# Memory splits, rotary rotation and memory statistics in another order, and the output product's strips in three PSUM banks

## The chip, the cores and the metric

The kernel runs on the 8 cores of one Trainium2 chip. Every core does the same program on its own 256 of the 2048 positions (with 64 positions before them as a halo) and reads all weights itself; the cores do not talk to one another. The metric is the device time of the slowest core, in microseconds. Each core has TensorE (PE, matrix products into the eight banks of PSUM), VectorE (DVE), ScalarE (ACT), GpSimd (POOL) and SyncE (SP, which issues nearly all DMAs). Engines wait for one another on semaphores.

## The reference: what is computed

One layer of a streaming encoder block over `x` (2048 x 1024) and 256 memory tokens `mem`:

```python
h = rms_norm(x, attn_norm_g)
q_a, k_a, v_a, z_b, q_m = split(h @ w_in)
o_a = swa_sink_attention(rope(q_a), rope(k_a), v_a, sinks)      # window of two chunks of 64
o_b = spatial_gating(gelu(z_b), ln_g, ln_b, w_s, b_s)
k_m, v_m = split(rms_norm(mem, mem_norm_g) @ w_mem_kv)
o_m = memory_cross_attention(q_m, k_m, v_m)
gates = sigmoid(h @ w_gate + b_gate)                            # three gates of 1024 channels
merged = gates[0] * (o_a @ wb_a) + gates[1] * (o_b @ wb_b) + gates[2] * (o_m @ wb_m)
x = x + merged @ w_out
x = x + square(relu(rms_norm(x, ffn_norm_g) @ w_ff1)) @ w_ff2
return rms_norm(x, final_norm_g)
```

## The kernel before, in words

Every product is done in three passes on numbers split in a high and a low part: high x high, high x low, low x high. A weight strip (128 x 1024 numbers) is loaded by SP into one of four RAW buffers, ACT writes its high part W_hi (`split_hi`, L560), DVE subtracts to get the low part W_lo (`split_lo`, L805), and PE may then use the strip. W_hi and W_lo have four buffers too. Strip `s` is number `s` in one long list: four projection strips are done together first, then strips 4 to 11 of the projection (5 is the values, 8 and 9 the gating values by token, 10 and 11 the memory queries), strips 12 to 15 of the memory keys and values (12 and 13 by token, into bank 5; 14 and 15 into bank 6), 24 gate strips (16 to 39), 8 of the branch product, 8 of the output product, and 64 of the feed-forward part. SP loads strip `s` once `split_lo` of strip `s - 4` is done; ACT splits strip `s` once PE is done with strip `s - 4`; DVE splits it right behind ACT, in a fixed place of its own program.

There is no scheduler: the order on each engine is the order in which the code of that engine is written. The loop over the gates (`for g in range(GATES)`) exists on PE, ACT and DVE, and a list of `if g == ...` lines puts the other work between gate strips. A slot `g` of ACT and DVE follows PE's strip `g`, so it runs while PE is in strip `g + 1`. DVE in slot `g` evicts the strip from PSUM (`evict`, L863), ACT turns it into a gate.

The parts that the change touches:

- **Memory splits.** The memory tokens are split like a weight: `mem_hi` on ACT and `mem_low` on DVE, eight tiles of 128 x 256 each, into M. Strip 12 (`by_token`, L268) reads tiles 0 to 3, strip 13 reads tiles 4 to 7, and PE waits tile by tile (`mem_ready`).
- **Rotation.** ACT makes SIN and COS from the angles (with a table load), `scale_angles` on DVE multiplies both by the norm factor, `turn_keys` rotates the keys (three operations of 128 x 320) and `turn_queries(0)`, `(1)`, `(2)` the queries (three of 128 x 1024). The first window's scores (`swa_scores(0)`, at gate `ATTEND` = 2 of PE) wait for `q_ready`, which `turn_queries(2)` raises.
- **Memory statistics.** The mean square of the memory tokens: ACT squares them (`mem_squares`), DVE adds them up in three folds (`mem_fold`, L847), PE sums over partitions (`token_stat`, L285), ACT scales (`mean_square`), POOL takes the power -0.5, DVE spreads it in rows (`rows_of`, L810), PE transposes (`spread`, L274), ACT copies the result (`mem_rstd_bc`, raising `mem_rstd_ready`), and DVE uses it to evict the memory keys and values (`evict_keys`, `evict_values`). They are wanted by `mem_scores(0)` at gate 14.
- **Output product.** Strips OUT0 to OUT0 + 7 are done side by side (high and low part of the activations in one 512-column matmul, L463, and a 256-column one, L464). Strip `m` went into bank `m % 2`; ACT copies the second half of the bank, DVE adds the first (`out_summed`, L1161), and PE may start strip `m` once `out_summed` of strip `m - 2` is there.

## Time and profile before

| | |
|---|---|
| median of 3 runs | 382.72 us (382.55 to 397.11) |
| the profiled execution: time, and span of its slowest core | 382.73 us, 380.9 us |
| spans of its 8 cores | 377.5 to 380.9 us |
| mean granted TensorE clock of its cores | 0.991 to 0.998 |
| PE busy | 368.0 us, 97% of the span, 2369 matmuls |
| DVE busy | 269.9 us, 71% |
| ACT busy | 212.2 us, 56% |
| chain that ended last | PE 80%, DMA 5%, DVE 5%, ACT 3% |
| DMA | 68.85 MB, mean 181 GB/s |

A share of busy time of 97% says that there is little idle time on PE to be had at all. The span runs from the first to the last instruction of a core; the time of an execution is some microseconds more. A timeline row gives the start of an instruction, its duration, its engine and line, what it writes and reads, and in brackets how long its engine was idle before it and what ended that. Durations overlap a little with the next instruction of the same engine, so the distance from one start to the next is what an instruction takes of its engine.

### The profile page before, as it was taken

To read this page: it belongs to the slowest core of one execution; us is meant where nothing else is said; L and a number is where in the kernel's file an instruction comes from. 1 tells how busy PE (TensorE), PEld (TensorE's weight loads), DVE (VectorE), ACT (ScalarE), POOL (GpSimd) and SP (SyncE) were. 2 spreads that over 40 slices of the span, in tenths; PEclk is the share of its full clock that TensorE was granted. 3 is DMA by queue.
4 is the path that set the end of the run, shared out by engine and by line. 5 is a ranking of instruction groups with operands and counts; after the bars stand their busy time and mean duration, and the time that the engine had idled before them with its cause. 6 is when DMAs were issued, how large, how long until landed. Compare 5 with 4: busy or idle time off the path is not lost.

```text
span 380.9 us, 6069 instructions; the slowest of 8 cores (377.5 to 380.9 us)
## 1 busy us (share of the span) xinstructions
PE 368.0 (97%) x2369; PEld 330.2 (87%) x2369; DVE 269.9 (71%) x407; ACT 212.2 (56%) x366; POOL 24.9 (7%) x37
## 2 busy tenths in 40 slices
PE   7999988999999999999999999999999999999992
PEld 6999988999989999997888888888888888888882
DVE  2885698589877675899988765488545874388653
ACT  4872885476647754343657863465435653365531
POOL 0050000000200000652000000000000000000000
PEclk9999999899999999999999999999999999999998
DMA  7999766354535555445585566455763557535502
GB/s 192 308 260 272 249 180 182 123 194 126 163 110 165 167 158 162 131 158 167 178 261 175 202 226 195 148 184 200 227 210 119 190 195 237 206 122 205 172 2 110
DMA packets 19500, 68.85 MB, mean 181 GB/s; under 512 B 2256, under 2 KB 2384, under 8 KB 19472
## 3 DMA queue, kind: packets, MB, share of 16 engines
q1 hardware_dynamic: 19008, 67.51, 56.5%
q0 software_dynamic: 320, 0.69, 0.7%
q8 instruction: 19, 0.31, 0.3%
q10 hardware_dynamic: 144, 0.26, 0.2%
q14 instruction: 9, 0.07, 0.1%
HBM read 66.72 MB, written 1.05 MB: 178 GB/s over the span
## 4 chain that ended last, share of the span: by engine, by line
PE 80%; DMA 5%; DVE 5%; issue 3%; ACT 3%; POOL 3%; POOLq 0%; SPq 0%; ACTq 0%; DVEq 0%
PE PS L463 19%; PE PS L464 9%; PE PS L231 8%; PE PS L534 7%; PE PS L532 7%; PE PS L533 7%; PE PS L232 7%; PE PS L233 7%; DMA RAW<-weights 3%; DMA XW<-xw 2%; POOL z_raw L1272 1%; PE PS L274 1%; DVE W_lo L805 1%; POOL z_raw L1270 1%; ACT W_hi L560 1%
## 5 line engine op out<-in xcount | busy, mean ns | idle before, releaser
L805 DVE TENSOR_TENSOR W_lo<-RAW,W_hi 128x1024 fp32r<-128x1024 f32 x116 | 144.7, 1248 | 38.1 <-ACT W_hi L560 37.8
L560 ACT ACTIVATE W_hi<-RAW 128x1024 fp32r<-128x1024 f32 x116 | 122.4, 1057 | 85.0 <-PE PS L534 42.9
L463 PE MATMUL PS<-H,W_hi 128*128 128x512 f32 x256 | 90.5, 398 | 0.0
L464 PE MATMUL PS<-H,W_lo 128*128 128x256 f32 x256 | 71.9, 281 | 0.0
L231 PE MATMUL PS<-H,W_hi 128*128 128x256 f32 (+1 forms) x240 | 70.5, 294 | 0.0
L232 PE MATMUL PS<-H,W_hi 128*128 128x256 f32 (+1 forms) x240 | 68.6, 286 | 0.0
L233 PE MATMUL PS<-H,W_lo 128*128 128x256 f32 (+1 forms) x240 | 68.5, 285 | 0.0
L463 PEld LDWEIGHTS PS<-H,W_hi 128*128 128x128 f32 x256 | 48.1, 188 | 11.8
L231 PEld LDWEIGHTS PS<-H,W_hi 128*128 128x128 f32 x240 | 46.5, 194 | 3.0 <-issue 2.6
L464 PEld LDWEIGHTS PS<-H,W_lo 128*128 128x128 f32 x256 | 48.4, 189 | 0.1
L232 PEld LDWEIGHTS PS<-H,W_hi 128*128 128x128 f32 x240 | 46.5, 194 | 0.0
L233 PEld LDWEIGHTS PS<-H,W_lo 128*128 128x128 f32 x240 | 46.5, 194 | 0.0
L1178 DVE TENSOR_TENSOR XW<-PS,XW 128x256 f32<-128x256 f32 x32 | 13.6, 424 | 24.8 <-ACT XW L767 24.8
L767 ACT ACTIVATE XW<-PS 128x256 f32<-128x256 f32 x32 | 12.3, 384 | 31.5 <-PE PS L464 31.4
L533 PE MATMUL PS<-W_lo,M 128*128 128x512 f32 x64 | 24.9, 389 | 0.0
L533 PE MATMUL PS<-W_lo,O_hi 128*128 128x512 f32 x64 | 24.9, 389 | 0.0
L532 PE MATMUL PS<-W_hi,O_hi 128*128 128x512 f32 x64 | 24.9, 389 | 0.0
L534 PE MATMUL PS<-W_hi,M 128*128 128x512 f32 x64 | 24.9, 389 | 0.0
L532 PE MATMUL PS<-W_hi,M 128*128 128x512 f32 x64 | 24.9, 389 | 0.0
L534 PE MATMUL PS<-W_hi,O_lo 128*128 128x512 f32 x64 | 24.9, 389 | 0.0
L463 PE MATMUL PS<-M,W_hi 128*128 128x512 f32 x64 | 23.1, 403 | 0.6 <-DVE W_lo L805 0.4
L1240 POOL TENSOR_TENSOR st<-st,mh 128x1 f32<-128x1 f32 (+2 forms) x6 | 5.1, 852 | 239.3 <-DVE st L1217 201.5
(188 smaller groups left out, 610.2 us busy)
## 6 DMA issues: line engine op xcount, KB each, us to landing
RAW<-weights SPq DMA_DIRECT2D x116, 512.0 KB, 4.4
XW<-xw SPq DMA_DIRECT2D x7, 416.0 KB, 9.1
mem_x<-memT SPq DMA_DIRECT2D x2, 512.0 KB, 10.9
yT<-G SPq DMA_DIRECT2D x3, 256.0 KB, 2.4
C<-small SPq DMA_DIRECT2D x1, 640.0 KB, 4.5
XW<-XW POOLq DMA_DIRECT2D x4, 128.0 KB, 9.7
mem_x<-gfin SPq DMA_DIRECT2D x1, 512.0 KB, 7.6
XW<-xw SPq DMA_DIRECT2D x1, 448.0 KB, 3.5
```

Of the source, the lines that this page charges most:

```text
L231: pe.matmul(out, wh, hi, start=start, stop=False, skip_group_check=shared)
L232: pe.matmul(out, wh, lo, start=False, stop=False, skip_group_check=shared)
L233: return pe.matmul(out, wl, hi, start=False, stop=stop, skip_group_check=shared)
L463: pe.matmul(out, wh, src[:, k, :, :].rearrange("p v t -> p (v t)"), start=start, stop=False)
L464: return pe.matmul(out[:, 0:T], wl, src[:, k, 0, :], start=False, stop=stop)
L532: pe.matmul(acc(half, t), hi[:, tokens], wh[:, cols], start=begin, stop=False)
L533: pe.matmul(acc(half, t), hi[:, tokens], wl[:, cols], start=False, stop=False)
L534: last = pe.matmul(acc(half, t), lo[:, tokens], wh[:, cols], start=False, stop=end)
L560: act.activation(W_hi[s % W_SLOTS][:], RAW[s % RAW_SLOTS][:], ACT.Copy).then_inc(sig["w_hi"], 1)
L767: act.activation(low_side[i % 2], bank((i + 2) % 3, T, T), ACT.Copy).then_inc(sig["low_side"], 1)
L805: dve.tensor_tensor(lo[:], raw, f32(hi[:]), ALU.subtract).then_inc(sig["w_lo"], 1)
L1178: dve.tensor_tensor(summed[i % 2], bank((i + 2) % 3, T), low_side[i % 2], ALU.add).then_inc(sig["ff1_evicted"], 1)
```

## The change

The same arithmetic is done; operations change their place, and some their bank and their waits. In order of time:

- ACT: `mem_hi(4)` to `(7)` and `split_hi(13)` go ahead of the three operations that make SIN and COS (they followed them).
- DVE: `mem_low(4)` to `(7)` go together, behind the split of strip 13; they came in two pairs, behind `scale_angles` and behind the split of strip 14. `scale_angles` goes behind the split of strip 15.
- DVE: `turn_keys` and the steps of `turn_queries` each go one or two slots forward (keys in slot 1 of the memory strips, steps 0 and 1 in slots 2 and 3, step 2 in gate slot 0). The three folds of the memory statistics, which were in memory slots 0 and 1, go into gate slots 1 and 2.
- The rest of the statistics moves three gates back on every engine: the sum on PE from gate 1 to 4, the scaling on ACT from slot 0 to 3, the rows on DVE from slot 1 to 4, the transposes on PE from 3 to 6, the copy on ACT from slot 2 to 5. Both use bank 7 in place of bank 4. The wait for `mem_rstd_ready` goes from the first window's transposes (gate 5) to its product with the values (gate 7), which writes bank 7. `evict_keys` goes from slot 6 to 8, `evict_values` from 8 to 10.
- The output product's strips go into banks 0, 1, 3, 0, 1, 3, ... and strip `m` waits for `out_summed` of strip `m - 3`; strip 2 waits for the seventh `term_ready`, the last reader of bank 3.

DVE's order shows the first of these. Before, from the split of memory tiles 0 to 3 on (M is the split memory, SIN and COS the angles, G at 1024 columns the first fold of the squares; W_lo1 is strip 13, W_lo2 strip 14, W_lo3 strip 15):

```order
L816 SCALAR_TENSOR_TENSOR M<-mem_x,XW,M 128x256 x4
L942 TENSOR_SCALAR st<-st 128x2
L805 TENSOR_TENSOR W_lo1<-RAW1,W_hi1 128x1024
L888 TENSOR_TENSOR SIN<-SIN,x_rstd_bc 128x320
L889 TENSOR_TENSOR COS<-COS,x_rstd_bc 128x320
L816 SCALAR_TENSOR_TENSOR M<-mem_x,XW,M 128x256 x2
L805 TENSOR_TENSOR W_lo2<-RAW2,W_hi2 128x1024
L816 SCALAR_TENSOR_TENSOR M<-mem_x,XW,M 128x256 x2
L805 TENSOR_TENSOR W_lo3<-RAW3,W_hi3 128x1024
L847 TENSOR_TENSOR G<-G 128x1024
```

and now:

```order
L820 SCALAR_TENSOR_TENSOR M<-mem_x,XW,M 128x256 x4
L946 TENSOR_SCALAR st<-st 128x2
L809 TENSOR_TENSOR W_lo1<-RAW1,W_hi1 128x1024
L820 SCALAR_TENSOR_TENSOR M<-mem_x,XW,M 128x256 x4
L809 TENSOR_TENSOR W_lo2<-RAW2,W_hi2 128x1024
L809 TENSOR_TENSOR W_lo3<-RAW3,W_hi3 128x1024
L892 TENSOR_TENSOR SIN<-SIN,x_rstd_bc 128x320
L893 TENSOR_TENSOR COS<-COS,x_rstd_bc 128x320
L809 TENSOR_TENSOR W_lo0<-RAW0,W_hi0 128x1024
```

The four memory tiles stand in one row ahead of strip 14's split; the angles are behind strip 15's split, and the first fold is gone from here.

What follows on DVE up to the third query step, before (G is a fold, k_rot and k_raw the keys, XW<-XW the queries, XW<-PS an eviction of a gate strip):

```order
L847 TENSOR_TENSOR G<-G 128x256
L805 TENSOR_TENSOR W_lo1<-RAW1,W_hi1 128x1024
L894 TENSOR_TENSOR k_rot<-k_rot,SIN 128x320
L895 TENSOR_TENSOR k_raw<-k_raw,COS 128x320
L897 TENSOR_TENSOR k_rot<-k_rot,k_raw 128x320
L805 TENSOR_TENSOR W_lo2<-RAW2,W_hi2 128x1024
L903 TENSOR_TENSOR XW<-XW,SIN 128x4x256
L863 TENSOR_TENSOR XW<-PS,x_rstd_bc 128x256
L905 TENSOR_TENSOR XW<-XW,COS 128x4x256
L805 TENSOR_TENSOR W_lo3<-RAW3,W_hi3 128x1024
L863 TENSOR_TENSOR XW<-PS,x_rstd_bc 128x256
L908 TENSOR_TENSOR XW<-XW 128x4x4x64
```

and now, up to the first fold:

```order
L898 TENSOR_TENSOR k_rot<-k_rot,SIN 128x320
L899 TENSOR_TENSOR k_raw<-k_raw,COS 128x320
L901 TENSOR_TENSOR k_rot<-k_rot,k_raw 128x320
L809 TENSOR_TENSOR W_lo1<-RAW1,W_hi1 128x1024
L907 TENSOR_TENSOR XW<-XW,SIN 128x4x256
L809 TENSOR_TENSOR W_lo2<-RAW2,W_hi2 128x1024
L909 TENSOR_TENSOR XW<-XW,COS 128x4x256
L867 TENSOR_TENSOR XW<-PS,x_rstd_bc 128x256
L912 TENSOR_TENSOR XW<-XW 128x4x4x64
L809 TENSOR_TENSOR W_lo3<-RAW3,W_hi3 128x1024
L867 TENSOR_TENSOR XW<-PS,x_rstd_bc 128x256
L851 TENSOR_TENSOR G<-G 128x1024
```

The third query step now follows the first gate's eviction and no longer the second's, and the first fold, which stood ahead of all of this, is behind the second gate's eviction.

The diff:

```diff
@@ -173,6 +173,9 @@
         def place(h):
             return 2 * (h % 2) + h // 2
 
+        def out_bank(m, n=512, o=0):
+            return bank((0, 1, 3)[m % 3], n, o)
+
         def acc(half, t):
             return bank(4 + 2 * half + t)
 
@@ -350,8 +353,6 @@
 
             def swa_turn(n):
                 pe.wait_ge(sig["p_ready"], (n + 1))
-                if n == 0:
-                    pe.wait_ge(sig["mem_rstd_ready"], 1)
                 for c in range(4):
                     last = turn(bank(4)[:, c * P:(c + 1) * P], probs[n % 2][:, c * P:(c + 1) * P])
                 last.then_inc(sig["turned"], 1)
@@ -360,6 +361,7 @@
                 pe.wait_ge(sig["probsT_copied"], n + 1)
                 if n == 0:
                     pe.wait_ge(sig["v_copied"], 1)
+                    pe.wait_ge(sig["mem_rstd_ready"], 1)
                 pe.wait_ge(sig["o_ready"], n)
                 for kv in range(2):
                     last = pe.matmul(bank(7)[CH * kv:CH * kv + CH, 0:256], v_tok[:, n * P + CH * kv:n * P + CH * kv + CH],
@@ -416,14 +418,13 @@
                 for n in range(NCH):
                     if g == 3 * n + ATTEND:
                         swa_scores(n)
-                if g == 1:
+                if g == 4:
                     pe.wait_ge(sig["mem_sum"], 3)
-                    pe.wait_ge(sig["act_evicted"], 5)
-                    token_stat(mem_sq, bank(4), (0, P), sig["mem_stat"])
-                if g == 3:
+                    token_stat(mem_sq, bank(7), (0, P), sig["mem_stat"])
+                if g == 6:
                     pe.wait_ge(sig["mem_rows_ready"], 1)
                     pe.wait_ge(sig["mem_ms"], 1)
-                    spread(mem_rows, bank(4), (0, P), sig["mem_spread"])
+                    spread(mem_rows, bank(7), (0, P), sig["mem_spread"])
                 if g == 14 + ATTEND:
                     sgu()
                 for t in range(NT):
@@ -485,8 +486,11 @@
             pe.wait_ge(sig["dve_evicted"], dve_evictions(GATE0 + GATES - 1))
             strip_pair(OUT0, (bank(0), bank(1)), merged, sig["merged_ready"], 2)
             for m in range(2, OUT):
-                pe.wait_ge(sig["out_summed"], m - 1)
-                strip_by_side(OUT0 + m, bank(m % 2), merged)
+                if m == 2:
+                    pe.wait_ge(sig["term_ready"], BRANCH - 1)
+                else:
+                    pe.wait_ge(sig["out_summed"], m - 2)
+                strip_by_side(OUT0 + m, out_bank(m), merged)
 
             def ff1_bank(i):
                 return bank((i + 2) % 3)
@@ -627,14 +631,14 @@
             for k in range(4):
                 mem_hi(k)
             split_hi(12)
+            for k in range(4, KC):
+                mem_hi(k)
+            split_hi(13)
             act.wait_ge(sig["angle"], 1)
             act.activation(SIN[:], ang[:], ACT.Sin, scale=col(C_SIGN)).then_inc(sig["trig"], 1)
             act.activation(turns[:], ang[:], ACT.Abs).then_inc(sig["trig"], 1)
             act.wait_ge(sig["trig"], 2)
             act.activation(COS[:], turns[:], ACT.Sin, bias=col(C_HALFPI), scale=-1.0).then_inc(sig["trig"], 1)
-            split_hi(13)
-            for k in range(4, KC):
-                mem_hi(k)
             split_hi(14)
             evict_qm(0)
             for j in range(2):
@@ -720,12 +724,12 @@
                         swa_exps(n + 1) if n + 1 < NCH else mem_exps(0)
                     if g == 3 * n + 4 + ATTEND:
                         swa_o(n)
-                if g == 0:
+                if g == 3:
                     act.wait_ge(sig["mem_stat"], 1)
-                    mean_square(bank(4, MT), ST_MEM_MS, MT, sig["mem_ms"])
-                if g == 2:
+                    mean_square(bank(7, MT), ST_MEM_MS, MT, sig["mem_ms"])
+                if g == 5:
                     act.wait_ge(sig["mem_spread"], 1)
-                    act.activation(mem_rstd_bc[:], bank(4, MEM), ACT.Copy).then_inc(sig["mem_rstd_ready"], 1)
+                    act.activation(mem_rstd_bc[:], bank(7, MEM), ACT.Copy).then_inc(sig["mem_rstd_ready"], 1)
                 if g == 3 + ATTEND:
                     gelu_tanh()
                 if g == 14 + ATTEND:
@@ -752,7 +756,7 @@
                 act.wait_ge(sig["strip_done"], OUT0 + m + 1)
                 if m >= 2:
                     act.wait_ge(sig["out_summed"], m - 1)
-                act.activation(low_side[m % 2], bank(m % 2, T, T), ACT.Copy).then_inc(sig["out_low"], 1)
+                act.activation(low_side[m % 2], out_bank(m, T, T), ACT.Copy).then_inc(sig["out_low"], 1)
                 act.wait_ge(sig["x1_ready"], m + 1)
                 act.activation(F[:, m, 0, :], x1[:, t], ACT.Copy, scale=col(C_GFFN + m)).then_inc(sig["hf_hi"], 1)
                 split_hi(OUT0 + m + W_SLOTS)
@@ -948,21 +952,16 @@
                     for k in range(4):
                         mem_low(k)
                 if s == QM_S:
-                    scale_angles()
-                if s in (QM_S, QM_S + 1):
-                    for k in range(4 + 2 * (s - QM_S), 6 + 2 * (s - QM_S)):
+                    for k in range(4, KC):
                         mem_low(k)
             for j in range(MEM_STRIPS):
                 split_lo(MEM0 + j + LO_AHEAD)
                 if j == 0:
-                    mem_fold(0)
+                    scale_angles()
                 if j == 1:
-                    mem_fold(1)
-                    mem_fold(2)
-                if j == 2:
                     turn_keys()
-                if j == 3:
-                    turn_queries(0)
+                if j >= 2:
+                    turn_queries(j - 2)
 
             def evict_values():
                 dve.wait_ge(sig["strip_done"], MEM0 + 2)
@@ -1086,13 +1085,18 @@
                         if n + 1 < NCH:
                             swa_tail(n + 1)
                         low(0, 4, n * CH, CH, n)
-                if g < 2:
-                    turn_queries(g + 1)
+                if g == 0:
+                    turn_queries(2)
                 if g == 1:
+                    mem_fold(0)
+                if g == 2:
+                    mem_fold(1)
+                    mem_fold(2)
+                if g == 4:
                     rows_of(mem_rows, ST_MEM_RSTD, MT, sig["mem_rstd"], sig["mem_rows_ready"])
-                if g == 6:
+                if g == 8:
                     evict_keys()
-                if g == 8:
+                if g == 10:
                     evict_values()
                 if g == 1 + ATTEND:
                     gelu_argument()
@@ -1158,7 +1162,7 @@
             for m in range(OUT):
                 t = slice(m * T, (m + 1) * T)
                 dve.wait_ge(sig["out_low"], m + 1)
-                dve.tensor_tensor(x1[:, t], bank(m % 2, T), low_side[m % 2], ALU.add).then_inc(sig["out_summed"], 1)
+                dve.tensor_tensor(x1[:, t], out_bank(m, T), low_side[m % 2], ALU.add).then_inc(sig["out_summed"], 1)
                 dve.wait_ge(sig["out_summed"], m + 1)
                 dve.tensor_tensor(x1[:, t], x1[:, t], x_at(m, HALO), ALU.add).then_inc(sig["x1_ready"], 1)
                 dve.wait_ge(sig["x1_ready"], m + 1)
```

## Rows read from the trace of the kernel before

**Rows 1.** the spans of the cores and their granted TensorE clock.
```profile
core 5: 380.9 us, clock 0.992
core 6: 380.0 us, clock 0.997
core 7: 379.7 us, clock 0.996
```

**Rows 2.** timeline of PE, core 5: start, us, work, xcount [idle before, releaser].
```profile
48.38 0.28 PE L270 MATMUL PS<-W_hi,M 128*128 128x256 f32 x1
49.90 0.36 PE L268 MATMUL PS<-W_hi,M 128*128 128x256 f32 x1 [1.24 <-DVE M L816]
...
51.73 0.38 PE L268 MATMUL PS<-W_hi,M 128*128 128x256 f32 x1 [0.17 <-DVE M L816]
...
67.12 1.06 PE L348 MATMUL PS<-k_rot,XW 64*128 64x128 f32 x8 [1.74 <-DVE XW L908]
...
78.73 0.72 PE L348 MATMUL PS<-k_rot,XW 64*128 64x128 f32 x8
```

**Rows 3.** waits of PE, core 7: us in total, times, longest.
```profile
PE PS L268 <- DVE M L816: 0.9, 2, 0.7
```

**Rows 4.** timeline of PE, core 6.
```profile
50.39 0.36 PE L268 MATMUL PS<-W_hi,M 128*128 128x256 f32 x1 [1.30 <-DVE M L816]
```

**Rows 5.** stretch of core 5: us, PE busy, clock, DMA share, GB/s.
```profile
65.00:71.00 6.00, 4.26 (x26) 0.72 0.51 171
...
208.00:240.00 32.00, 32.00 (x158) 1.00 0.64 207
```

**Rows 6.** timeline of PE, core 0.
```profile
66.42 0.71 PE L348 MATMUL PS<-k_rot,XW 64*128 64x128 f32 x8 [1.74 <-DVE XW L908]
...
76.54 0.72 PE L348 MATMUL PS<-k_rot,XW 64*128 64x128 f32 x8
```

**Rows 7.** timeline of ACT, core 5.
```profile
43.52 1.28 ACT L631 ACT_TABLE_LOAD   x1
...
46.25 1.04 ACT L560 ACTIVATE W_hi<-RAW 128x1024 fp32r<-128x1024 f32 x1
47.20 1.70 ACT L569 ACTIVATE M<-mem_x,XW 128x256 fp32r<-128x256 f32 x4
...
53.31 2.00 ACT L560 ACTIVATE W_hi<-RAW 128x1024 fp32r<-128x1024 f32 x2
```

**Rows 8.** timeline of DVE, core 5, 44 to 70 us.
```profile
44.85 1.67 DVE L816 SCALAR_TENSOR_TENSOR M<-mem_x,XW,M 128x256 fp32r<-128x256 f32 x4
...
52.14 1.23 DVE L805 TENSOR_TENSOR W_lo<-RAW,W_hi 128x1024 fp32r<-128x1024 f32 x1
...
54.59 1.22 DVE L805 TENSOR_TENSOR W_lo<-RAW,W_hi 128x1024 fp32r<-128x1024 f32 x1
55.73 1.22 DVE L847 TENSOR_TENSOR G<-G 128x512 f32<-128x512 f32 x2
...
57.99 0.48 DVE L894 TENSOR_TENSOR k_rot<-k_rot,SIN 128x320 f32<-128x320 f32 x1
...
65.41 0.42 DVE L863 TENSOR_TENSOR XW<-PS,x_rstd_bc 128x256 f32<-128x256 f32 x1 [0.62 <-PE PS L233]
65.76 1.22 DVE L908 TENSOR_TENSOR XW<-XW 128x1024 f32<-128x1024 f32 x1
...
68.22 0.49 DVE L991 TENSOR_SCALAR PS<-PS,XW 128x256 f32<-128x256 f32 x1
...
69.67 0.16 DVE L999 TENSOR_TENSOR st<-st,XW 128x4 f32<-128x4 f32 x1
```

**Rows 9.** timeline of DVE, core 5, output product.
```profile
176.23 1.22 DVE L805 TENSOR_TENSOR W_lo<-RAW,W_hi 128x1024 fp32r<-128x1024 f32 x1
177.45 0.42 DVE L1161 TENSOR_TENSOR G<-PS,XW 128x256 f32<-128x256 f32 x1
```

**Rows 10.** timeline of PE, core 5, output product.
```profile
177.93 0.50 PE L463 MATMUL PS<-M,W_hi 128*128 128x512 f32 x1 [0.24 <-DVE G L1161]
```


## The prediction, made before the changed kernel was run

> **What bounds the kernel now.** I read the cores first, then the waits and the timeline of PE, then the timelines of DVE and ACT around each place where PE stood idle. The three slowest cores end at 380.9, 380.0 and 379.7 us [rows 1]. PE is busy nearly all the time, so only its few stops are worth anything. On core 5 there are three that the change can reach. PE stops at strip 13, for split memory tiles (1.24 us), and at the strip behind it, which is part of the same lateness (0.17) [rows 2]. It stops for 1.74 us before the first window's scores, for the rotated queries (XW, L908) [rows 2]. And it stops for 0.24 us at the third strip of the output product, for the sum that frees its bank [rows 10]. A fourth thing hangs on the second stop: on core 5 the granted clock is 0.72 on the mean from 65 to 71 us [rows 5], so for part of it PE ran at 1.2 GHz in place of 2.4. From the first scores to the second scores core 5 takes 78.73 - 67.12 = 11.61 us [rows 2]; core 0, which made the same stop of 1.74 us, takes 76.54 - 66.42 = 10.12 [rows 6]. The slow clock costs core 5 1.5 us, and it is what makes core 5 the slowest. The same stretch gives the length of a gate strip: it holds three strips, scores (0.65) and two small sets of transposes (0.9 in all), so a strip is 2.86.
>
> **Memory splits.** On ACT the table load and the SIN and COS operations took from 43.52 to 46.25, and only then came the split of strip 13 and memory tiles 4 to 7 [rows 7]. Now these two come first: tiles from 43.5, at 0.4 each, the split of 13 from 45.1 to 46.1. The rest of ACT's order behind them is as it was, so the split of strip 14 keeps its start at 48.8. DVE is done with tiles 0 to 3 at 44.85 + 1.6 = 46.45 [rows 8], takes strip 13 (a full-sized subtraction takes 1.14 from start to start, 54.59 to 55.73 [rows 8]) to 47.7, and tiles 4 to 7 to 49.3. PE wants tile 4 at 48.38 + 0.12 = 48.50 and the others 0.7 apart; they are there from 48.1 on, 0.4 apart. The stop is gone. Each stop costs some 0.16 more than its idle time (49.90 - 48.38 = 1.52, where 0.12 is the normal distance, against 1.24 idle), so core 5 gets 1.41 + 0.32 = 1.7 us, core 6 with 1.30 + 0.17 idle 1.8 [rows 4], core 7 with 0.9 idle 1.2 [rows 3]. Next late is strip 14: DVE finishes it at about 51.1, PE wants it at 48.50 + 2.86 = 51.36. That holds by 0.1 to 0.2 only.
>
> **Rotation.** The old stop followed from the order alone: the third query step stood behind the eviction of gate 1, the strip that ends where the scores begin, so eviction and step (0.35 + 1.22, 65.41 to 66.98 [rows 8]) were always waited for. Now it stands behind the eviction of gate 0, one strip earlier, and the question is whether DVE is in time. Its split of strip 15 keeps its place at 52.14 [rows 8], since ACT's does. Then: split 1.14 and SIN, COS (two operations of the size of a key step, 0.4 each from start to start) give 54.1; the split of strip 16 waits for ACT until 54.3 [rows 7] and ends 55.5; keys, three steps, 1.3 (0.48 each [rows 8]): 56.8; split 17, query step 0, split 18, query step 1 at 1.14 each: 61.4; eviction 0.35 and step 2 at 1.22: 62.9, and 0.14 more until PE starts (66.98 to 67.12). PE, without stops, is at the scores at 48.50 + 5 x 2.86 = 62.8. So 0.2 us of the 1.74 stay: a gain of 1.5. The bounds are 1.74, if nothing stays, and 0.7, if DVE is a whole split later than I add up. SP's loads wait for the same splits and move with them; strips 13 to 19 are split in the order of before and not later against PE.
>
> **Statistics.** The three folds (1.14 each for the first and for the two small ones together [rows 8]) leave a time in which DVE had waits and come into gate slots 1 and 2, in which the rotation was. Continuing DVE from 62.9: split, eviction, fold, split (3.8), the head of the first softmax (68.22 to 69.75, 1.5 [rows 8]), eviction 0.35, folds 1.14: 69.7, seen by PE at 69.8. PE starts the scores at 63.1, then two gates: 63.1 + 0.65 + 5.72 = 69.4, and gate 4 now begins with the sum over those folds. That is a new wait of 0.3, and behind it in PE's queue stand all later gates. Its bounds are 0, and 1.4 if again one split more is due. Later DVE catches up: slots 3 and 4 hold the same as before plus at most the rows, and slot 5 holds only an eviction and a split, 1.5 in a strip of 2.86. The product of the first window at gate 7 now waits for the copy of the statistics; ACT makes it in slot 5, by my sum 1 us before PE comes, so nothing. POOL's power moves with ACT's scaling, in front of nothing that is due. The key and value evictions (about 0.8 each) go to slots 8 and 10 and are wanted at gate 14: nothing.
>
> **Clock.** Where the 1.74 us stop goes down to 0.2 or 0.3, I expect no fall of the clock behind it: even the whole 1.74 us left core 0's clock alone. Core 5 gets its 1.5 us back.
>
> **Output product.** The sum of strip 0 starts at 177.45 on DVE and frees the bank at 177.87; PE starts strip 2 at 177.93 [rows 9, 10]. With the third bank it need not wait for that, but the weights of this strip are the subtraction from 176.23, done 177.45 [rows 9], so PE can start at 177.6: 0.3 gained. Bank 3's last reader, the seventh term, is long done.
>
> **Sum.** Core 5: 380.9 - 1.7 - 1.5 + 0.3 - 1.5 - 0.3 = 376.2. Core 6: 380.0 - 1.8 - 1.5 + 0.3 - 0.3 = 376.7. Core 7: 379.7 - 1.2 - 1.5 + 0.3 - 0.3 = 377.0, now the slowest. The profiled execution took 382.73 where its slowest core spanned 380.9, 1.8 more, and it agrees with the median of 382.72. So 377.0 + 1.8 = **378.8 us**, 1.0% less.
>
> **Rivals.**
> 1. *The clock falls on some core behind a leftover wait.* Cores 5 and 0 answered the same stop differently, and the slowest of eight counts. With a fall on a core that is among the slow ones: 378.8 + 1.5 = 380.3. Against it: the waits left are short. Chance 0.17.
> 2. *The wait only moves.* DVE is a split (1.1) later than my sum at the scores; PE then is later too, so at the folds only some 0.4 comes on top: 378.8 + 1.5 = 380.3, and with a fall of the clock 381.8. For it: my sum has no reserve, every DVE step stands end to end from 54.3 to 69.7. Chance 0.14.
> 3. *Slower than before.* DVE does not take the folds in: they hold PE up in full at gate 4 (2.3), the first scores still wait their 1.7, and both stops are followed by slow clock (1.5 each): 378.8 + 2.0 + 1.5 + 3.0 = 385.3. It decides once DVE is more than 2.2 us behind my sum at gate 1; for it speaks only that idle DVE time is gone there. Chance 0.05.
> 4. *The rotating banks cost the clock.* PE changes banks strip by strip and stands short times between them, and the clock keeps falling back to 1.2 GHz through the output product: its six single strips, 8 pairs of 0.35 each, take twice their 2.8 us, 378.8 + 16.9 = 395.7. Against it: the feed-forward strips already go through three banks in turn, at a granted clock of 1.00 from 208 to 240 us [rows 5]. Chance 0.01. The Trainium skill, "TensorE: Matmul & The Clock Gate", section "A second HAM failure mode: psum-queue depth-cycling", describes this for a kernel that cycles through banks each iteration; by that rule the result would be this rival's, and the trace does not bear it out for the strips shown.
> 5. *Better than forecast*: nothing stays of either wait, and core 7 loses its early delays too, 377.2 or less. Chance 0.08.
>
> **Numbers.** The forecast itself (377.3 to 380.0) has 0.55. The range that leaves out no more than 2 in 10 takes in the first rival and most of the second: 377.2 to 381.5. Two per cent, about what a measurement of this kernel can tell from no change, is 7.65 us: faster by that much (under 375.1) would need more than all the stops shown, 0.02; slower by that much (over 390.4) needs rival 4 or something unseen, 0.02; within 2% 0.96.
>
> **What would show it.** In the changed profile PE has no stop at strips 13 and 14; the stop before the first scores is 0.2 (0 to 0.7), and the clock behind it stays at 1.00 on all cores; a wait of about 0.3 for G stands before the sum at gate 4; the third output strip starts less than 0.1 late, for W_lo, not for G; no core ends later than 377.5. Wrong would be a stop at strip 14 (the margin of 0.1), a stop over 0.7 at the scores, or a wait at gate 7 for the copied statistics.

## The result and the profile after

Four executions of the changed kernel took 377.98 us on the median (377.70 to 378.21). Four of the kernel before had a median of 383.23: three took 382.55 to 383.74, the fourth was a slow one of 397.11, and the ratio compares fast executions only. It is 0.986 with a 95% interval of 0.983 to 0.989, so the gain is clear of noise and under the 2% mark. The forecast was 378.8 with a range of 377.2 to 381.5.

The cores of the profiled execution (span, and mean granted TensorE clock):

```profile
core 5: 375.6 us, clock 0.994
core 6: 376.4 us, clock 0.996
core 7: 374.5 us, clock 0.997
```

The slowest core is now core 6 with 376.4, and the execution took 378.21. Core 5 was at 380.9 and core 6 at 380.0 [rows 1]. The page of the trace gives the busy time of the engines and the chain of waits:

```profile
PE 366.3 (97%) x2369; PEld 328.5 (87%) x2369; DVE 269.8 (72%) x407; ACT 211.6 (56%) x366; POOL 25.4 (7%) x37
PE 80%; DMA 7%; DVE 4%; issue 3%; POOL 2%; ACT 1%; SPq 1%; POOLq 0%; DVEq 0%; ACTq 0%
```

PE's busy time fell only from 368.0 to 366.3 us. What was gained were stops, and slow clock behind one of them. PE on core 5 of the changed kernel, from the first memory strip to the second window's scores (line numbers are 3 or 4 higher than before):

```profile
45.62 0.36 PE L271 MATMUL PS<-W_hi,M 128*128 128x256 f32 x1 [0.16 <-DVE M L820]
...
63.26 0.71 PE L351 MATMUL PS<-k_rot,XW 64*128 64x128 f32 x8
69.90 0.60 PE L288 MATMUL PS<-one,G 128*128 128x1 f32 x4
73.86 0.71 PE L351 MATMUL PS<-k_rot,XW 64*128 64x128 f32 x8
```

The three stops of [rows 2] are gone; a bracket of 0.16 at strip 12 is what is left in this stretch. The scores are 3.86 us earlier (67.12 to 63.26), and the block of scores takes 0.71 where it took 1.06. From scores to scores it is now 73.86 - 63.26 = 10.60, where it was 11.61. DVE on the same core:

```profile
44.99 1.67 DVE L820 SCALAR_TENSOR_TENSOR M<-mem_x,XW,M 128x256 fp32r<-128x256 f32 x4
46.57 0.17 DVE L946 TENSOR_SCALAR st<-st 128x2 f32<-128x2 f32 x1
46.65 1.22 DVE L809 TENSOR_TENSOR W_lo<-RAW,W_hi 128x1024 fp32r<-128x1024 f32 x1
47.78 1.67 DVE L820 SCALAR_TENSOR_TENSOR M<-mem_x,XW,M 128x256 fp32r<-128x256 f32 x4
50.02 1.23 DVE L809 TENSOR_TENSOR W_lo<-RAW,W_hi 128x1024 fp32r<-128x1024 f32 x1 [0.57 <-ACT W_hi L564]
52.29 1.23 DVE L809 TENSOR_TENSOR W_lo<-RAW,W_hi 128x1024 fp32r<-128x1024 f32 x1 [1.04 <-ACT W_hi L564]
...
54.55 1.23 DVE L809 TENSOR_TENSOR W_lo<-RAW,W_hi 128x1024 fp32r<-128x1024 f32 x1 [0.23 <-ACT W_hi L564]
...
61.56 0.42 DVE L867 TENSOR_TENSOR XW<-PS,x_rstd_bc 128x256 f32<-128x256 f32 x1
61.90 1.22 DVE L912 TENSOR_TENSOR XW<-XW 128x1024 f32<-128x1024 f32 x1
...
64.50 1.22 DVE L851 TENSOR_TENSOR G<-G 128x1024 f32<-128x1024 f32 x1
...
68.63 1.21 DVE L851 TENSOR_TENSOR G<-G 128x512 f32<-128x512 f32 x2
```

Tiles 4 to 7 are split at 47.78, right behind strip 13. From 54.55 on, DVE of this core has no idle time until after the folds: it bounds this stretch as the forecast said. It does so on cores 2, 5 and 6; on core 7 DVE is idle for 0.73 us ahead of the first gate's eviction and in time for the scores. Two stretches of core 5 (us, busy time of PE, of its weight loads, DVE, ACT and POOL, granted clock, DMA share, GB/s):

```profile
65.00:71.00 6.00, 6.00 (x50) 5.81 (x50) 5.79 (x11) 2.92 (x12) 0.00 (x0) 1.00 0.56 175
174.00:190.00 16.00, 16.00 (x95) 14.00 (x94) 14.73 (x25) 10.29 (x19) 0.00 (x0) 1.00 0.63 205
```

The clock of 0.72 from 65 to 71 us [rows 5] is 1.00 now, and the output product with its three banks runs at 1.00 with PE busy all the time.

To compare all cores, I take distances between marks that both kernels have: the first memory strip, the first scores, the second scores, the first output strip, the first transposes behind the output product. In microseconds, before and after, for the three cores of the forecast (from the timelines of PE):

| stretch | core 5 | core 6 | core 7 |
|---|---|---|---|
| start to first memory strip | 45.62, 45.62 | 45.99, 45.89 | 45.95, 45.06 |
| to the first scores | 21.50, 17.64 | 21.63, 17.61 | 20.99, 17.37 |
| to the second scores | 11.61, 10.60 | 10.12, 10.59 | 10.11, 10.35 |
| to the output product | 92.23, 92.43 | 92.23, 92.44 | 92.23, 92.44 |
| to the transposes behind it | 35.33, 34.45 | 34.78, 34.95 | 34.80, 34.46 |
| to the end | 174.61, 174.86 | 175.25, 174.92 | 175.62, 174.82 |

The first three rows behind the start hold the change; so does the fifth, but its value jumps between two levels, 0.5 apart, from core to core in both kernels (34.8 and 35.3 before, 34.45 and 34.95 after). The statistics' sum and transposes have moved over two marks. The sum costs PE 0.45 us (its block and a slower start of the matmuls behind it), the transposes 0.21. The stretch to the first scores lost the sum; the next one gained the sum and lost the transposes, 0.24 in all; the stretch to the output product gained the transposes.

### The profile page after: what moved, and what is told of

Its sections match the earlier page's. It is cut to its first block, busy times and chain, and to the rows that moved or that the text cites. A ratio compares the mean times of both kernels' runs of the same rounds, so it can differ in the third digit from the quotient of the medians.

```text
span 376.4 us, 6068 instructions; the slowest of 8 cores (374.1 to 376.4 us)
## 1 busy us (share of the span) xinstructions
PE 366.3 (97%) x2369; PEld 328.5 (87%) x2369; DVE 269.8 (72%) x407; ACT 211.6 (56%) x366; POOL 25.4 (7%) x37
## 4 chain that ended last, share of the span: by engine, by line
PE 80%; DMA 7%; DVE 4%; issue 3%; POOL 2%; ACT 1%; SPq 1%; POOLq 0%; DVEq 0%; ACTq 0%
PE PS L464 20%; PE PS L465 10%; PE PS L234 8%; PE PS L537 7%; PE PS L536 7%; PE PS L538 7%; PE PS L235 7%; PE PS L236 7%; DMA RAW<-weights 7%; DVE W_lo L809 2%; PE PS L277 1%; SPq L204 1%; POOL z_raw L1276 1%; DVE z_raw L1135 1%; POOL z_raw L1274 1%
```

## The experiments

The questions: is the gain the sum of the parts, as the forecast added it up? What does each part give alone? Is DVE's order the reason why the stops are gone? And do the small waits that are left hide anything more? The experiments ran on four chips, and these differ in the clock that they grant. So times are compared only between kernels on one chip, and each chip is named with the time of the kernel before. Where distances in traces of two chips are set side by side, the text says so.

### On a chip whose clock is below full: before 390.20 us

**Splits alone.** ACT's `mem_hi(4)` to `(7)` and `split_hi(13)` ahead of the angles, `mem_low(4)` to `(7)` together and `scale_angles` behind the split of strip 15, as in the change; the folds and the rotation keep their slots. The part of the diff on ACT:

```diff
+            for k in range(4, KC):
+                mem_hi(k)
+            split_hi(13)
...
-            split_hi(13)
-            for k in range(4, KC):
-                mem_hi(k)
```

> The kernel before with the memory splits alone in the new order (on ACT tiles 4 to 7 and the split of strip 13 ahead of SIN and COS, on DVE tiles 4 to 7 together, the angles behind the split of strip 15, the first fold right behind them). Theory A, each stop is its own: the stops at strips 13 and 14 go (1.2 to 1.8 us by core), the 1.74 us stop at the first scores stays to 0.05, since the third query step still stands behind the eviction of gate 1, and so does the slow clock behind it on some cores; 1.2 to 1.8 less than before, 381.0 to 381.5. Theory B, the lateness of DVE only moves: the stop at the scores grows by what was gained, about 3 us, time as before, 382.7 to 383.2.

Measured: 389.58, ratio 1.000 (0.997 to 1.002). The stops at strips 13 and 14 were gone on all cores, the stop at the scores was 1.7 on all. That is neither theory: a stop had gone, the other had not grown, and nothing was gained. The stretch from the first memory strip to the scores took 20.8 to 21.6 us. One row of core 5 says why little can be read from this chip:

```profile
45.00:62.00 17.00, 17.00 (x130) 17.00 (x129) 15.28 (x24) 12.10 (x17) 0.00 (x0) 0.81 0.62 188
```

PE is granted 0.81 there (0.81 to 0.84 on all cores). At that pace the tiles come in time for the most part, also with the old splits: the next experiment keeps them, and has a stop for them on three cores only, of 0.6 us at most.

**Rotation and statistics alone.** The change without the splits and without the three banks:

```diff
-            for k in range(4, KC):
-                mem_hi(k)
-            split_hi(13)
...
-                strip_by_side(OUT0 + m, out_bank(m), merged)
+                strip_by_side(OUT0 + m, bank(m % 2), merged)
```

This diff is against the changed kernel; `mem_low` in two pairs and `scale_angles` are as before, too.

> The kernel before with the rotation and the memory statistics alone in the new order (keys and queries a slot or two earlier, folds in gate slots 1 and 2, statistics three gates later in bank 7). Theory A: the stops at strips 13 and 14 stay (1.5 us on the slow cores); PE is later by them than in the changed kernel, so DVE is in time at the scores and at the sum over the folds, both waits 0; the 1.74 and the slow clock behind it (1.5 on the cores that had it) go: slowest core 378.3, time 380.1. Theory B, the clock falls behind any stop of this size: a core still shows a stretch at 1.2 GHz behind the stop at strip 13, time 381.6 or more.

Measured: 386.68, ratio 0.991 (0.988 to 0.994): 3.5 us less, where 2.6 had been expected. The stop before the scores is gone on all cores.

**Three banks alone.**

```diff
+        def out_bank(m, n=512, o=0):
+            return bank((0, 1, 3)[m % 3], n, o)
...
-                pe.wait_ge(sig["out_summed"], m - 1)
-                strip_by_side(OUT0 + m, bank(m % 2), merged)
+                if m == 2:
+                    pe.wait_ge(sig["term_ready"], BRANCH - 1)
+                else:
+                    pe.wait_ge(sig["out_summed"], m - 2)
+                strip_by_side(OUT0 + m, out_bank(m), merged)
```

> The kernel before with the three banks of the output product alone. Theory A: the wait of 0.24 us for G before the third strip of the output product goes, what is left there is under 0.1 for W_lo, nothing else moves against the strips around it: 0.3 less, 382.4 to 382.9, not to be told from before by the time, only by the trace. Theory B (changing banks brings PE's clock down): granted clock under 1.00 in the output product, 7 us and more.

Measured in one execution: 392.4, against 388.3 to 399.1 for 26 executions of the kernel before, so no verdict on a gain of 0.3. The wait for G is gone. The granted clock from 173 to 200 us was 0.85 to 0.89, about as in the two kernels above, which keep two banks (0.86 to 0.89).

**The first fold early again**: all of the change, but the largest fold back in memory slot 0, which gives DVE 1.1 us more to do ahead of the scores.

```diff
                 if j == 0:
                     scale_angles()
+                    mem_fold(0)
...
-                if g == 1:
-                    mem_fold(0)
```

> The changed kernel with the first fold (1.14 us on DVE) put back into memory slot 0, behind the angles and ahead of the queries. If DVE's work up to the scores stands end to end, as the sum had it, it comes 0.9 to 1.1 us later there (some 0.2 is taken up by its wait for the split of strip 16): the wait at the first scores goes from 0.13 to 1.0 to 1.2 us, the wait before the sum at gate 4 goes to nothing, time 0.8 to 1.0 above the changed kernel, 378.8 to 379.0; with the clock falling behind the longer stop on a slow core up to 380.4. If DVE had idle time to spare there, the wait stays under 0.3 and the time at 378.0.

Measured: 386.60, ratio 0.991 (0.988 to 0.994). The list of PE's waits shows none at the scores. At a clock of 0.84 from 45 to 62 us on core 5 PE needs some 19.3 us from the first memory strip to the scores, in place of 17.4, and the fold disappears in that. The expected wait of 1.0 to 1.2 us was for a PE at full clock, and so this experiment does not decide what the place of the fold is worth there; the changed kernel itself did not run on this chip either. What it shows is that the margin is a matter of PE's clock as much as of DVE's order.

### On a second such chip: before 396.21 us

The whole change, the two parts again, and a version that takes away the waits which the changed kernel has left. That version has the last query step ahead of the first gate's eviction, folds 1 and 2 ahead of the first window's softmax, and in the second output strip the six products with high weights that can go ahead of the wait for its low weights:

```diff
+                if g == 0:
+                    turn_queries(2)
...
+                    mem_fold(1)
+                    mem_fold(2)
...
+                        if first == 0 and j == 1 and hi_first:
+                            pe.wait_ge(sig["w_hi"], s + j - HALVED + 1)
```

> The changed kernel itself, beside the others of this set. Theory A (the change takes away stops of PE on DVE): at a granted clock of 1.00 the stops at strips 13 and at the first scores are there to be taken away and the ratio is 0.986, as measured first. Where the granted clock is down at 0.81 between 45 and 65 us, PE itself is later there, the stop at strip 13 is covered before the change already, and only the stop at the scores and the output strip are left: 2 to 3.5 us, ratio 0.991 to 0.995. Theory B (the gain is in the clock alone): the ratio stays 0.986 with the clock down too.

> The splits alone again, beside the changed kernel on this chip. Theory A: with a granted clock of 1.00 at 45 to 54 us it gains what the stop at strips 13 and 14 costs, 1.2 to 1.8 us (ratio 0.995 to 0.997); with the clock at 0.81 there it gains nothing (1.000). Theory B, that the lateness moves on to the scores, needs a stop there of more than 1.74; the last run showed 1.7.

> Rotation and statistics alone again. Theory A: it gains the 1.74 us at the scores whatever the clock, and up to 1.5 more on cores that had slow clock behind that stop: 1.7 to 3.3 us, ratio 0.991 to 0.9955, and together with the splits alone and 0.3 for the banks it adds up to the changed kernel within 0.5 us. Theory B, the two parts need one another: the sum of the parts is 1 us or more off the whole.

> The changed kernel with three more moves: the third query step ahead of the eviction of gate 0 (0.35 us of DVE out of the way to the scores), the two small folds ahead of the first softmax head (1.5 us out of the way to the sum at gate 4), and in the output product the second strip's six high-weight products before its wait for the low part, then the six low ones. It takes away the waits that the changed trace still shows: 0.13 at the scores, 0.15 at gate 4, 0.37 at the second output strip and its restart of 0.15: 0.5 to 0.9 us less than the changed kernel, ratio 0.984 to 0.985 at full clock. If the order of the high and low products costs something at each change of width, the last gain is lost and 0.3 is left.

Measured: 393.58, 396.48, 392.83 and 393.45. Against before: -2.6, +0.3, -3.4 and -2.8; no interval is on record for these. The splits give nothing, the rotation gives it all, and the version without waits gives what the change gives. Nor do the parts add up to the whole within the 0.5 us of theory A: with 0.3 for the banks they come to -3.4. On die 0, which is the slower one here, the whole change takes 19.30 us from memory strip to scores on all four cores, the rotation alone 18.72 to 19.54: the same. That the rotation alone was 0.7 us better than the whole is not settled. One thing goes with it: from 173 to 200 us die 0 was granted 0.81 in the two kernels with three banks, whose PE never stands there, and 0.86 in the two with two banks:

```profile
173.00:200.00 27.00, 27.00 (x138) 23.99 (x137) 21.94 (x38) 15.79 (x27) 0.00 (x0) 0.81 0.63 183
```

(whole change, core 0), and splits alone, core 0:

```profile
173.00:200.00 27.00, 26.86 (x145) 23.64 (x144) 23.26 (x37) 14.24 (x25) 2.45 (x2) 0.86 0.62 190
```

It could be the 0.7 us: 138 matmuls for 145 in 27 us is, by an estimate from these two rows, up to 1.3 us. On the chip of before 390.20 the evidence is mixed. The kernel with three banks alone had 0.85 to 0.89 there; the one with the first fold early, which has three banks too, had 0.81 on cores 4 and 5 and 0.86 or 0.87 on the others; the two with two banks had 0.86 to 0.89. So three banks are not shown to lower the clock of a throttled chip, and not cleared of it either.

### On a chip with full clock: before 382.92 us

On this chip the granted clock is 1.00 from 20 to 62 us on all cores, so PE meets its stops here.

> The splits alone, a third time, for a stretch from the first memory strip to the first scores at a granted clock of 1.00. Theory A (the stop at strip 13 exists only where PE runs at its full clock in the projection ahead of it): with 1.00 at 20 to 54 us on a core, the stops at strips 13 and 14 are gone and the way from the first memory strip to the first scores is 19.8 us (the kernel before took 21.5 on cores with the stop and 19.8 on the one without), the 1.74 us stop stays, 1.5 us less than before. With the granted clock at 0.81 there the way is 21.5 as with the order of before, and nothing is gained. Theory B (these splits never mattered, the first result came from the rotation alone): 21.5 at full clock too.

Measured for the splits alone: 383.19, ratio 1.001 (0.999 to 1.003). My theory was wrong. The stops at strips 13 and 14 are gone, and the stop at the scores has grown, by 1.0 to 1.35 us on six cores. Waits of PE on core 6 (us in total, times, longest), PE's row at the scores, and the stretch behind:

```profile
PE PS L348 <- DVE XW L908: 2.9, 1, 2.9
```
```profile
66.08 1.23 PE L348 MATMUL PS<-k_rot,XW 64*128 64x128 f32 x8 [2.93 <-DVE XW L908]
```
```profile
62.00:71.00 9.00, 6.07 (x35) 5.67 (x34) 6.78 (x11) 4.05 (x14) 0.95 (x1) 0.70 0.53 172
```

DVE on the same core shows the reason:

```profile
53.65 1.22 DVE L847 TENSOR_TENSOR G<-G 128x1024 f32<-128x1024 f32 x1
54.78 1.22 DVE L805 TENSOR_TENSOR W_lo<-RAW,W_hi 128x1024 fp32r<-128x1024 f32 x1
55.92 1.21 DVE L847 TENSOR_TENSOR G<-G 128x512 f32<-128x512 f32 x2
...
64.39 0.41 DVE L863 TENSOR_TENSOR XW<-PS,x_rstd_bc 128x256 f32<-128x256 f32 x1
64.73 1.21 DVE L908 TENSOR_TENSOR XW<-XW 128x1024 f32<-128x1024 f32 x1
```

With PE some 1.8 us earlier, DVE has no idle time from 51.7 to the last query step, where it had some before (0.62 in front of the eviction [rows 8]); a gate's eviction, which followed PE at once, now comes 1.2 us late itself. That is how much the stop has grown (2.93 for 1.74). The other 1.74 is the old one: the last query step still stands behind the eviction of gate 1. The two rows with folds are 2.3 us of DVE's time in this stretch, more than the 1.2, and nothing needs their result before gate 14; so by these rows the growth would go with them. No run moves the folds alone at full clock, so their share beside that of the query steps' earlier slots is argued, not shown. From the first memory strip to the scores it took 20.7 to 21.0 on six cores, against 20.9 to 21.6 on seven cores in the trace of before, taken in another set of runs; theory B's 21.5 was not met either. What was left of the gain went behind the longer stop. Behind these stops (1.74 to 3.09 us) the clock fell on four cores and not on the others: from scores to scores it took 10.11 or 10.12 on cores 2, 3, 5 and 7, 11.6 on cores 0 and 4, 12.8 and 12.9 on cores 1 and 6.

> Rotation and statistics alone, a third time. Theory A: at a granted clock of 1.00 from 45 to 62 us the way from the first memory strip to the first scores is 17.6 + 1.6 = 19.2 us where a core has the stop at strip 13 (the statistics' sum of 0.36 is no longer in it), and 17.4 where it has not, with no wait at the scores in the first case; where the clock is 0.81, 19.3 as in the changed kernel. Theory B, that the splits' order is needed for the queries to be in time: a wait of 0.3 us or more at the scores on cores that had the stop at strip 13.

Measured for rotation and statistics alone: 380.36, ratio 0.994 (0.992 to 0.996). The stop at the scores is gone on all cores, from scores to scores it is 10.35 or 10.36 on all, and the clock there is 1.00. The stop for the memory tiles stays, on core 7:

```profile
49.34 0.36 PE L268 MATMUL PS<-W_hi,M 128*128 128x256 f32 x1 [0.87 <-DVE M L814]
...
64.32 0.72 PE L348 MATMUL PS<-k_rot,XW 64*128 64x128 f32 x8
```

It costs 1.5 to 2.0 us from memory strip to scores where it is full: 18.9 to 19.3 on cores 0, 3, 4 and 7, against 17.37 without any stop. The others have 17.6 to 18.1. That is theory A.

Means over the eight cores, in us, of four traces. The first and the last are those of the first result, the other two are of this chip; the granted clock was 1.00 in all of them up to the first scores:

| kernel | memory strip to first scores | first to second scores | sum |
|---|---|---|---|
| before | 21.15 | 10.49 | 31.64 |
| splits alone | 20.57 | 11.17 | 31.74 |
| rotation and statistics alone | 18.50 | 10.36 | 28.86 |
| whole change | 17.46 | 10.52 | 27.98 |

Alone the splits win 0.6 us ahead of the scores and lose it behind them, to slow clock. On top of the rotation they are worth 0.9: 1.0 ahead of the scores, less some 0.15 of wait at gate 4 behind them. The three banks come later and are not in these sums.

### The whole change and the version without waits, once more

> The changed kernel once more, beside the next one and the rotation alone of the last call. At full clock (granted clock 0.99 or more on every core) my theory is that the parts do not add: rotation and statistics alone gave 0.9936, the splits alone 1.001, and all of it gave 0.9859 on the first chip, so the splits with the three banks are worth 2 to 3 us on top of the rotation: ratio 0.985 to 0.988 here, about 377.5 to 378.5 us. Rival: the first chip flattered it, and the parts add after all: 0.9945 or so. On a chip that grants 0.81 between 45 and 62 us: 0.991 to 0.994, and no wait in the PE's list from the first memory strip to the scores.

> The changed kernel, and three moves that take what it still waits for: the last query eviction ahead of the gate eviction and the folds of heads 1 and 2 ahead of the first windowed head (scores wait of 0.13 to 0.2 us, sum at gate 4 0.15 us late), and the high-weight products of the second output strip ahead of its low weights (0.37 us). At full clock: 0.5 to 0.7 us less than the changed kernel in the same call, ratio lower by 0.001 to 0.002, if TensorE is what bounds each of the three places. Rival: the folds of heads 1 and 2 are only wanted later, and now push the first head's softmax back, so that the wait comes up behind gate 4: no difference or up to 0.5 us more. At 0.81 between 45 and 62 us the waits are covered: no difference.

The chip granted one die far less than the other, 0.83 against 0.99, so that the time of the kernel is the time of die 0: 421.54 before, 418.42 for the whole change, 419.08 for the version without waits. Die 1 is nearer to full clock. The spans of its slowest core, median of 11, 11 and 8 executions: 381.4, 377.2 and 377.35 us. So the whole change is worth 4.2 us there, 1.1%, and 3.4 on the mean of the four cores (380.1 to 376.7). The rotation alone, on the chip of before 382.92 and read in the same way, was worth 2.8 and 3.35 us on the slowest core of the two dies, and 2.6 and 2.9 on the mean of a die. That leaves 0.5 to 1.4 us for the splits and the banks together, across two chips. And die 1 was not at full clock in the projection, where PE runs up to the memory strips; core 5 of the changed kernel:

```profile
20.00:45.00 25.00, 25.00 (x196) 24.99 (x195) 15.45 (x26) 12.21 (x23) 5.31 (x9) 0.92 0.83 246
```

Its first memory strip starts at 46.69 us, where that of the first result started at 45.62, so part of the stop at strip 13 can have been covered in the kernel before. By the times alone the worth of the splits on top of the rotation is not settled; the traces above, and the stops of 1.5 to 2.0 us that the rotation alone keeps, say that there is some.

The version without waits gave nothing. It did what it was written for: the distance from the first memory strip to the scores is 17.37 on all four cores of die 1, from scores to scores 10.35 or 10.36 (the changed kernel has 17.36 to 17.44, and 10.58 on one core). That is 0.07 and 0.22 us on one core. The wait for the low weights in the output product is gone too, but this is what came in its place, PE on core 5:

```profile
171.51 0.50 PE L464 MATMUL PS<-M,W_hi 128*128 128x512 f32 x1 [0.40 <-DVE M L1149]
```

and this is the wait of the changed kernel on the same chip:

```profile
169.79 0.50 PE L464 MATMUL PS<-M,W_hi 128*128 128x512 f32 x1 [0.36 <-DVE W_lo L809]
```

PE now passes the weights and waits some 2 us later in the same pair of strips, for a merged tile, which the same DVE makes behind the same chain of splits. 0.36 gone, 0.40 new.

## Why the forecast came out, point by point

The total came out in the forecast range, and most steps with it. Two readings of the prediction were wrong all the same: which cores are the slowest, and what the splits are worth by themselves. Part of the good agreement by core was luck.

- **The three slowest cores were not 5, 6 and 7.** The trace of before has a core between the first two of them, and this is its line before and after:

```profile
core 3: 380.8 us, clock 0.991
```
```profile
core 3: 374.1 us, clock 0.995
```

  Core 3 had the same stop of 1.74 us and the same slow clock behind it as core 5 (11.61 from scores to scores). The prediction left it out. By the prediction's own terms it would have come to 380.8 - 1.8 - 1.5 + 0.3 - 1.5 - 0.3 = 376.0, under core 7's 377.0, so the forecast does not change.
- **Memory splits: the order of events as forecast, the size too.** Forecast 1.7, 1.8 and 1.2 us on cores 5, 6 and 7. Counted from the first memory strip, PE starts strip 14 1.81, 1.95 and 1.37 us earlier than before (core 5: 53.26 - 45.62 = 7.64 became 51.45 - 45.62 = 5.83). DVE took strip 13 at 46.65 and tiles 4 to 7 at 47.78 (forecast 46.45 and 47.7). Strip 14 was done at 50.02 + 1.14 = 51.16, forecast 51.1, and PE did not wait for it.
- **What this part is worth alone: not seen.** The sum took it as a gain of its own. At full clock it gave the time nothing: most of the lateness is met again at the scores, 2.9 us in place of 1.7, and the rest went to slow clock behind the longer stop on some cores. The total held because the rotation's term was worked out for DVE's new order and for PE with the splits' gain in it. What failed is the reading of the terms as prices of single edits: I expected the splits alone to keep their gain, and in three experiments they did not.
- **Rotation: 1.5 forecast, 1.6 measured on core 5, 1.8 on core 7** (what is left of the 3.86 and 3.62 us after the splits and 0.45 for the sum that moved away). I had the last query step end at 62.9. It ended at 61.90 + 1.22 = 63.12, and PE started 0.14 later, at 63.26. PE's last matmul ahead of it started at 62.85, so it was 0.41 to the scores, where the core without a wait (core 7, 62.22 to 62.43) has 0.21: 0.2 is left, as forecast, on cores 2, 5 and 6. On the other five nothing is left (17.37 from memory strip to scores). That was the rival "better than forecast" for those cores; core 6, now the slowest, is not one of them.
- **Statistics: right in kind, too large in size.** I forecast a new wait of 0.3 at gate 4. On core 5 the sum came 69.90 - 69.63 = 0.27 us behind the matmul ahead of it, where 0.12 is the normal distance: a wait of 0.15, and 0.24 with the slower block behind it (0.60 for 0.50). On core 7 it was 0.12 (68.81 to 68.93): none, nor on core 3. The folds ended at 68.63 + 1.14 = 69.77, forecast 69.7; what I had too early was PE, at 69.4 for 69.75. Part of that is a slip: 63.1 + 0.65 + 5.72 is 69.47. No product at gate 7 waited for the statistics.
- **Clock: as forecast.** 1.5 us back on core 5. From scores to scores 11.61 became 10.60. Cores without slow clock or wait went from 10.12 to 10.36, the sum less the transposes; 0.24 more is the wait at gate 4. So the slow clock was 1.49. Rival 1 didn't happen on any core: with nothing above 0.25 us left to wait for from the memory strips to the second scores, the granted clock from 65 to 71 us was 1.00.
- **Output product: as forecast, 0.35 for 0.3.** The third strip starts at 172.93, 0.07 later than without any wait, for its low weights and not for G. DVE's rows there, of the changed kernel:

```profile
171.56 1.22 DVE L809 TENSOR_TENSOR W_lo<-RAW,W_hi 128x1024 fp32r<-128x1024 f32 x1
172.78 0.42 DVE L1165 TENSOR_TENSOR G<-PS,XW 128x256 f32<-128x256 f32 x1
```

  PE starts the strip 0.15 us after the sum of strip 0 has begun, so it has not waited for its end, and 0.15 us after the weights are done. Both levels of the stretch fell by 0.35.
- **The sum per core.** Forecast 376.2, 376.7 and 377.0 for cores 5, 6 and 7, measured 375.6, 376.4 and 374.5. The steps themselves came to 5.0, 3.7 and 3.5 us, where 4.7, 3.3 and 2.7 were forecast. The rest is luck: on core 5 the jump of 0.5 us behind the output product fell to the changed kernel's favour, on core 6 against it. Core 7 missed by 2.5, and 1.7 of that lies outside the change: 0.89 before the first memory strip and 0.80 behind the output product. Its early delays were my reason for the slowest core, and they were of one execution only.
- **Rival 2, the wait only moves**, didn't happen for the whole change and did in large part for the splits alone. It was right as a mechanism. What tells the two kernels apart on DVE are 2.3 us of folds and the earlier slots of the query steps.
- **Rival 3** would have shown a wait of 2.3 at gate 4; 0.15 is there.
- **Rival 4, rotating banks cost the clock.** The trace says no: 1.00 from 174 to 190 us with three banks in turn. The section "A second HAM failure mode: psum-queue depth-cycling" of the page "TensorE: Matmul & The Clock Gate" of the Trainium skill tells of a kernel that goes through banks in turn, idles shortly between groups of matmuls and keeps losing its clock. Here PE was busy all of that stretch and its clock stayed at 1.00; the measurement decides. On chips with a lower clock the question is open, as said above.

## What to carry to other kernels

A stop that ends with one engine's late work is worth its length only if that engine is in time at the next place too: add up the follower's order up to its next idle time, with the leader moved forward by the gain. Look there for work that nobody needs yet (here 2.3 us of folds) and move it out of the follower's tight stretch; in this case that and the earlier query steps went together, and the gain of the splits came through only with them. The same goes for small waits further on: 0.36 us taken at one place came back as 0.40 some 2 us on, on the same chain.

## What the runs showed of the hardware

- **The granted clock belongs to the chip and the die.** The kernel before took 382.9 us on one chip (and 382.7 to 383.2 in the first result), and 390.2, 396.2 and 421.5 on three others. The changed kernel on the last of these, core 0 and core 4, same stretch:

```profile
45.00:62.00 17.00, 17.00 (x130) 17.00 (x129) 14.29 (x21) 9.93 (x16) 0.00 (x0) 0.81 0.62 187
45.00:62.00 17.00, 17.00 (x144) 17.00 (x143) 13.83 (x19) 11.49 (x18) 0.00 (x0) 1.00 0.62 196
```

  The same program on the same chip does 130 or 144 matmuls in 17 us. The page "TensorE: Matmul & The Clock Gate", Part 1, of the Trainium skill tells of a limit to 13/16 of the clock, 0.81, once three cores of a die run dense matmuls, for as long as the load lasts. Three chips show that value in long stretches; the first result and the chip of before 382.92 don't in their traces, at mean clocks of 0.988 and more with all eight cores at work. There the measurement decides. What an edit is worth depends on it: the stop for memory tiles, up to 1.3 us at 1.00, is hidden on most cores at 0.81.
- **A stop costs more than its length, but not on every core.** Behind stops of 1.74 us in the kernel before core 0 and five others lost nothing and cores 3 and 5 lost 1.5. Behind 2.8 to 3.1 us in the kernel with the splits alone cores 2, 3 and 5 lost nothing, core 0 lost 1.5 and cores 1 and 6 lost 2.7 and 2.8; core 4 lost 1.5 behind only 1.74. In that kernel PE had no stop between the first memory strip and this one on any core. What decides is open.
- **DVE's splits take 1.22 or 1.76 us.** On core 5 of the changed kernel, DVE and then POOL just ahead of the output product:

```profile
167.12 1.76 DVE L809 TENSOR_TENSOR W_lo<-RAW,W_hi 128x1024 fp32r<-128x1024 f32 x1
```
```profile
166.95 0.85 POOL L1274 TENSOR_TENSOR z_raw<-z_raw 128x256 f32<-128x256 f32 x1 [2.02 <-DVE z_raw L1135]
167.88 1.60 POOL L1276 TENSOR_TENSOR z_raw<-z_raw 128x256 f32<-128x256 f32 x1
```

  The split has 1.76 with POOL at work beside it, where it has 1.22 at 171.56 with POOL idle. All six long splits of this core (1.75 or 1.76) overlap such POOL operations, and none without overlap is long. But overlap is not enough: this split has its usual 1.22 while POOL, from 147.36 on, takes 1.66:

```profile
147.20 1.22 DVE L809 TENSOR_TENSOR W_lo<-RAW,W_hi 128x1024 fp32r<-128x1024 f32 x1
```

  Why one engine or the other pays is open. The second output strip waits (0.36) for a split of this chain. Moving POOL's work away from it was not tried.
